# A two-layer hybrid decoder trunk on eight cores: the attention fold of layer 0 moved ahead of the convolution, and layer 1's weights stored in bf16 in their first pass

**Trace summary.** One profiled execution on the slowest core, in us unless ns is written; L12 is line 12 of the kernel. 1 busy time (PEld: TensorE's weight loads), 2 busy tenths in 40 slices (PEclk: granted clock), 3 DMA queues, 4 the chain that ended last, 5 costly groups with the idle time before them and its releaser, 6 DMA issues.

```text
span 3278.6 us, 50343 instructions; the slowest of 8 cores (3265.4 to 3278.6 us)
## 1 busy us (share of the span) xinstructions
PE 3163.8 (96%) x15954; PEld 1508.1 (46%) x16240; DVE 1763.6 (54%) x2906; ACT 1372.8 (42%) x2772; POOL 310.9 (9%) x434
## 2 busy tenths in 40 slices
PE   6789999899999999999999999999999999999998
PEld 2435544444454444544445444454445444454443
DVE  6755426864357533675456743486445753367433
ACT  3455313664137521574216731276413752157421
POOL 1221111121002000020000200011000200002000
PEclk9999999999999999999999999999999999999999
DMA  7976995768854221547867222343336422152211
GB/s 181 174 158 127 205 211 157 184 122 154 173 181 168 78 78 65 167 117 158 196 203 240 78 78 77 94 139 128 109 121 179 171 78 78 65 164 94 83 74 63
DMA packets 234368, 440.06 MB, mean 134 GB/s; under 512 B 112800, under 2 KB 126368, under 8 KB 233888
## 3 DMA queue, kind: packets, MB, share of 16 engines
q1 hardware_dynamic: 211200, 347.68, 32.5%
q0 software_dynamic: 22912, 89.14, 16.8%
HBM read 432.56 MB, written 100.66 MB: 163 GB/s over the span
## 4 chain that ended last, share of the span: by engine, by line
PE 87%; DMA 4%; ACT 3%; issue 3%; DVE 3%; DVEq 0%; SPq 0%; ACTq 0%; POOLq 0%
PE ps L412 49%; PE ps L681 27%; PE ps L588 6%; DMA ybc<-arena 2%; PE ps L481 2%; ACT arena L841 1%; PE ps L627 1%; DMA arena<-xT 1%; PE ps L608 1%; DMA arena<-wts 1%; ACT arena L741 1%; DMA arena<-ybc 1%; DVE arena L1238 1%; DVE arena L365 0%; PE ps L520 0%
## 5 line engine op out<-in xcount | busy, mean ns | idle before, releaser
L412 PE MATMUL ps<-arena 128*128 128x512 bf16 x8087 | 1804.7, 380 | 19.8 <-DVE arena L1111 4.3
L412 PEld LDWEIGHTS ps<-arena 128*128 128x128 bf16 x8256 | 806.1, 98 | 979.0 <-issue 26.7
L681 PE MATMUL ps<-arena 128*128 128x512 bf16 x4016 | 883.4, 379 | 4.2
L1286 DVE TENSOR_TENSOR arena<-arena 128x512 bf16<-128x512 f32 x512 | 354.3, 692 | 505.2 <-ACT arena L937 505.2
L681 PEld LDWEIGHTS ps<-arena 128*128 128x128 bf16 x4096 | 400.7, 98 | 482.4
L937 ACT ACTIVATE arena<-ps 128x512 f32<-128x512 f32 x512 | 305.5, 597 | 553.4 <-PE ps L412 543.2
L741 ACT ACTIVATE arena<-arena 128x512 bf16<-128x512 f32 x392 | 240.0, 619 | 692.6 <-DVE arena L1317 679.6
L1030 DVE TENSOR_TENSOR arena<-arena 128x512 f32<-128x512 f32 x392 | 268.4, 689 | 149.3 <-ACT arena L741 146.8
L1315 DVE TENSOR_TENSOR arena<-ps,arena 128x512 f32<-128x512 f32 x128 | 88.4, 691 | 418.5 <-PE ps L681 418.5
L588 PE MATMUL ps<-arena 128*128 128x512 bf16 x992 | 234.5, 379 | 1.7
L887 ACT ACTIVATE arena<-arena 128x512 bf16<-128x512 f32 x256 | 184.4, 720 | 115.4 <-DVE arena L1238 112.1
(11 more groups left out here) (85 smaller groups left out, 1656.0 us busy)
## 6 DMA issues: line engine op xcount, KB each, us to landing
arena<-wtb SPq DMA_DIRECT2D x244, 512.0 KB, 4.2
arena<-wts POOLq DMA_DIRECT2D x156, 512.0 KB, 11.0
arena<-xT SPq DMA_DIRECT2D x80, 512.0 KB, 9.0
wtb<-arena SPq DMA_DIRECT2D x78, 512.0 KB, 11.4
arena<-wbf SPq DMA_DIRECT2D x60, 480.0 KB, 4.8
arena<-waq SPq DMA_DIRECT2D x32, 512.0 KB, 9.8
arena<-wvw SPq DMA_DIRECT2D x32, 512.0 KB, 6.9
outT<-arena SPq DMA_DIRECT2D x32, 512.0 KB, 4.3
```

The source lines that it names most:

```text
L412: ins = e.matmul(ps, lhsT=w3[:, k, jj * 128:(jj + 1) * 128], rhs=rhs(k), start=(k == 0), stop=(k == 7))
L681: ins = e.matmul(ps, lhsT=wk(p, 128)[:, k % 16, :], rhs=part(hid, k, s), start=(k == 0), stop=(k == 31))
L1286: e.tensor_tensor(out=part(hid, cc * 4 + j, s), in0=t.full, in1=t.full, op=ALU.mult).then_inc(hidd.hit(*key), 1)
```

**Old kernel.**

| what | value |
|---|---|
| time, median of 3 runs | 3281.0 us (3278.28 to 3707.43) |
| the profiled execution's own time | 3280.11 us |
| its span on the slowest core (core 4) | 3278.6 us; the eight cores 3265.4 to 3278.6 us |
| mean granted clock, by core | 0.992 to 0.994 |
| TensorE (PE) busy | 3163.8 us, 96% |
| weight load of TensorE (PEld) busy | 1508.1 us, 46% |
| VectorE (DVE) busy | 1763.6 us, 54% |
| ScalarE (ACT) busy | 1372.8 us, 42% |
| GpSimd (POOL) busy | 310.9 us, 9% |
| DMA moved | 440.06 MB, mean 134 GB/s |

**Reference program.**

```python
D_MODEL, BATCH, SEQ, DEPTH = 1024, 8, 4096, 2
D_A, D_B, K_A, K_B = 512, 512, 3, 31
N_MEM, N_XHEADS, XHEAD_DIM, D_FF = 256, 4, 256, 4096
...
def mixer_block(u, w_in, conv_a_w, conv_b_w, conv_b_bias, ln_b_g, ln_b_b, w_out):
    z = jnp.einsum("bsd,de->bse", u, w_in)
    b_a, c_a, h_a, v_b, g_b = jnp.split(z, [D_A, 2 * D_A, 3 * D_A, 3 * D_A + D_B], axis=-1)
    y_a = b_a * causal_dwconv(c_a * h_a, conv_a_w)
    glu = v_b * jax.nn.sigmoid(g_b)
    cb = causal_dwconv(glu, conv_b_w) + conv_b_bias
    y_b = jax.nn.silu(layer_norm(cb, ln_b_g, ln_b_b))
    return jnp.einsum("bse,ed->bsd", jnp.concatenate([y_a, y_b], axis=-1), w_out)

def memory_cross_attention(q_in, m, w_q, w_kv, w_xo):
    q = (q_in @ w_q), 4 heads of 256;  k, v = split(m @ w_kv), 4 heads of 256, 256 memory tokens
    p = softmax(q k^T / sqrt(256));  return (p v) @ w_xo
...
def reference(x, mem, ...):
    h = x
    for l in range(DEPTH):
        h = h + mixer_block(rms_norm(h, norm_mix_g[l]), ...)
        h = h + memory_cross_attention(rms_norm(h, norm_x_g[l]), rms_norm(mem, norm_mem_g[l]), ...)
        h = h + jnp.square(relu(rms_norm(h, norm_ffn_g[l]) @ w_up[l])) @ w_down[l]
    return rms_norm(h, final_g)
```

**Change tried.** In pass 0 the fold of layer 0 now stands between gates and taps, in the order of the loads and in the programs of all five engines; the memory's norm is computed within the gates, its scaling for layer 0 on VectorE within the gates too, and the products are stored right after the GLU's transfers. The bands of layer 0 are built in other places: 0 and 1 at the end of the fold, 2, 3, 4 and 6 around the taps, 5 on GpSimd. All weights of layer 1 are now stored in bf16 in pass 1; before, its FFN's 32 weights were cast from f32 in passes 1 and 3 and stored in pass 3. In the diff the lines that only replace `cc in BP` by `cc in BP[l]` are left out.

```diff
@@ -33,10 +33,9 @@
 GC = 3
 NT = (NG + GC - 1) // GC
 BD = (2, 4, 6)
-BP = (7, 9)
+BP = ((5, 7, 9), (7, 9))
 NST = 12
-BANDS_AT = ({(0, 3): (0,), (1, 0): (1, 2), (1, 1): (3,), (1, 2): (4,), (1, 3): (5, 6)},
-            {(0, 2): (0,), (0, 3): (1,), (1, 0): (2,), (1, 1): (3,), (1, 2): (4,), (1, 3): (5, 6)})
+BANDS_AT = {(0, 2): (0,), (0, 3): (1,), (1, 0): (2,), (1, 1): (3,), (1, 2): (4,), (1, 3): (5, 6)}
 RING = 10
 SLOT = 2048
 NLAG = NM * PH
@@ -132,7 +131,7 @@
 def weight(n, nlayers, c):
 
     l, ti = n % nlayers, n // nlayers
-    return ("f" if ti <= (l > 0 and c >= C_UP) else "w"), l * NW_L + c
+    return ("w" if ti else "f"), l * NW_L + c
 
 
 def load_order(ntiles, nlayers):
@@ -148,13 +147,14 @@
     for n in range(ntiles * nlayers):
         l = n % nlayers
         b = l * NWB_L
-        seq += [weight(n, nlayers, c) for c in (C_G, C_V, C_G + 1, C_V + 1, C_C, C_H)]
-        seq += [("c", l * NT + i) if n < nlayers else ("b", b + W_CONV + i) for i in range(NT)]
-        seq += [weight(n, nlayers, c) for c in (C_B, C_C + 1, C_H + 1, C_B + 1)]
+        seq += [weight(n, nlayers, c) for c in (C_G, C_V, C_G + 1, C_V + 1)]
         if n == 0:
             for hd in range(4):
                 seq += kv(0, hd) + (prod(0, hd - 1) if hd else [])
             seq += prod(0, 3)
+        seq += [weight(n, nlayers, c) for c in (C_C, C_H)]
+        seq += [("c", l * NT + i) if n < nlayers else ("b", b + W_CONV + i) for i in range(NT)]
+        seq += [weight(n, nlayers, c) for c in (C_B, C_C + 1, C_H + 1, C_B + 1)]
         seq += [weight(n, nlayers, C_OUT + i) for i in range(4)]
         seq += [("b", b + W_AQ + i) for i in range(4)]
         seq += [("b", b + W_VW + i) for i in range(4)]
@@ -341,7 +341,7 @@
         cast_early = list(range(C_UP))
         saved_at = {c: place_of[("f", c)][0] for c in range(C_UP, C_K)}
         if ntiles > 1:
-            saved_at.update({l * NW_L + c: place_of[("f", l * NW_L + c)][c >= C_UP] for l in range(1, nlayers) for c in range(C_K)})
+            saved_at.update({l * NW_L + c: place_of[("f", l * NW_L + c)][0] for l in range(1, nlayers) for c in range(C_K)})
 
         def stored(kind, cid):
             return st[store_at[(kind, cid)] % NST]
...
@@ -442,8 +442,10 @@
                                 chan(n - 1, "fin", 1, accb[1])
                         for jj in range(2):
                             in_group("V", n, w[2 * jp + 1], jj, s, 2 * jp + jj)
-                        if (s, jp) == (0, 0) and n == 0:
+                        if (s, jp) == (0, 1) and n == 0:
                             chan_next(0, 1)
+                        if (s, jp) == (1, 0) and n == 0:
+                            mem_norm()
                 for jp in range(2):
                     free(w[2 * jp:2 * jp + 1], ("G", n, 1, 2 * jp + 1))
                     free(w[2 * jp + 1:2 * jp + 2], ("V", n, 1, 2 * jp + 1))
@@ -454,8 +456,6 @@
                     for jj in range(2):
                         in_group("C", n, sc, jj, s, 2 * jp + jj)
                         in_group("H", n, sh, jj, s, 2 * jp + jj)
-                        if n == 0 and (jp, s, jj) == (1, 0, 0):
-                            norm_sums(n)
                 free((sc, sh), ("H", n, 1, 2 * jp + 1))
 
             def conv(n):
@@ -503,7 +503,7 @@
                 for s in range(NS):
                     for jj in range(2):
                         in_group("B", n, p, jj, s, 2 * jp + jj)
-                if jp == 0 and n:
+                if jp == 0:
                     norm_sums(n)
                 free((p,), ("B", n, 1, 2 * jp + 1))
 
@@ -695,15 +695,13 @@
             q.wait_ge(ini, "ones")
             for n in range(NP):
                 gates(n)
+                if n == 0:
+                    fold(0)
                 taps(n, 0)
-                if n == 0:
-                    mem_norm()
                 conv(n)
                 gate_b(n, 0)
                 taps(n, 1)
                 gate_b(n, 1)
-                if n == 0:
-                    fold(0)
                 attend(n)
                 up(n)
                 down(n)
@@ -963,13 +961,13 @@
                 if n == 0:
                     q.wait_ge(vld, 0)
                     chan(("R", 0, "mix", 0), RA[0], None)
+                    gate_in(0, 0, 0)
+                    gate_in(0, 0, 1)
                     for c in range(8):
                         q.wait_ge(xa[4 + c // 2], 0)
                         square(-1, "N", 1, c, h[1].c(c), RA[1])
-                        if c in (2, 5):
-                            gate_in(0, 0, c // 3)
                     chan(("R", 0, "mix", 1), RA[1], None)
-                    for s, j in ((0, 2), (0, 3), (1, 0), (1, 1), (1, 2), (1, 3)):
+                    for s, j in ((0, 2), (0, 3), (1, 0), (1, 1)):
                         gate_in(0, s, j)
                     for c in range(8):
                         q.wait_ge(mld[c // 4], 0)
@@ -977,19 +975,19 @@
                             q.wait_ge(ac, -1, "N", 1, 7)
                         e.activation(out=sqs[c // 2].full[:, (c % 2) * NMEM:(c % 2 + 1) * NMEM], in_=memf[c // 4].c(c % 4),
                                      func=AF.Square).then_inc(sqd.hit("M", c), 1)
+                    q.wait_ge(full, "M")
+                    e.activation(out=rmem.full, in_=psums[7][:, 0:NMEM], func=AF.Ln, scale=1.0 / D, bias=vcol(V_EPS)).then_inc(rr.hit("ln", "M"), 1)
+                    q.wait_ge(rr, "ln", "M")
+                    e.activation(out=rmem.full, in_=rmem.full, func=AF.Exp, scale=-0.5).then_inc(rr.hit("M"), 1)
+                    gate_in(0, 1, 2)
+                    gate_in(0, 1, 3)
+                    fold(0)
                 else:
                     gates(n)
                 touch(AF.Ln)
                 taps(n)
-                if n == 0:
-                    q.wait_ge(full, "M")
-                    e.activation(out=rmem.full, in_=psums[7][:, 0:NMEM], func=AF.Ln, scale=1.0 / D, bias=vcol(V_EPS)).then_inc(rr.hit("ln", "M"), 1)
-                    q.wait_ge(rr, "ln", "M")
-                    e.activation(out=rmem.full, in_=rmem.full, func=AF.Exp, scale=-0.5).then_inc(rr.hit("M"), 1)
                 conv(n)
                 swish_and_taps(n)
-                if n == 0:
-                    fold(0)
                 touch(AF.Ln)
                 attend(n)
                 up(n)
@@ -1047,13 +1045,24 @@
                 e.scalar_tensor_tensor(out=h[s].c(c), in0=h[s].c(c), scalar=vcol(V_FINAL + c), in1=RC[s].full, op0=ALU.mult,
                                        op1=ALU.mult).then_inc(fin.hit(n, s, c), 1)
 
+            def mem_scale(l):
+                q.wait_ge(rr, "M")
+                for c in range(8):
+                    e.scalar_tensor_tensor(out=memn[l].c(c), in0=memf[c // 4].c(c % 4), scalar=vcol(l * NV_L + V_MEM + c),
+                                           in1=rmem.full, op0=ALU.mult, op1=ALU.mult).then_inc(mn.hit(l, c), 1)
+
             def gates(n):
                 for s in range(NS):
                     for j in range(4):
                         gate_out(n, s, j)
-                        if n < nlayers:
-                            for cc in BANDS_AT[n > 0].get((s, j), ()):
+                        if 0 < n < nlayers:
+                            for cc in BANDS_AT.get((s, j), ()):
                                 build_band(q, n, cc)
+                        if (n, s, j) == (0, 1, 1):
+                            mem_scale(0)
+                        if (n, s, j) == (0, 0, 1):
+                            for c in range(8):
+                                add_square(-1, "N", 1, c)
                         if (s, j) == (0, 1):
                             for c in range(8):
                                 if n == 0:
@@ -1091,18 +1100,28 @@
                                 in1=tmps[c_tile[("C", n, s, j)]].full, op=ALU.mult).then_inc(chv.hit(*key), 1)
 
             def taps(n):
+                def band(*ccs):
+                    for cc in ccs:
+                        build_band(q, n, cc)
+
+                if n == 0:
+                    band(2, 3)
                 taps1(n, 0, 0)
                 taps1(n, 0, 1)
                 taps2(n, 0, 0)
+                if n == 0:
+                    band(4)
                 taps1(n, 1, 0)
                 taps2(n, 0, 1)
                 taps1(n, 1, 1)
+                if n == 0:
+                    band(6)
                 taps2(n, 1, 0)
                 if n < nlayers:
-                    build_band(q, n, 8)
+                    band(8)
                 taps2(n, 1, 1)
                 if n < nlayers:
-                    build_band(q, n, 10)
+                    band(10)
 
             def conv_out(n, cc):
                 key = ("cw", n, cc)
@@ -1227,6 +1246,8 @@
                     kv(l, hd)
                     if hd > 0:
                         prod(l, hd - 1)
+                build_band(q, 0, 0)
+                build_band(q, 0, 1)
                 prod(l, 3)
 
             def resid(n, stage, s, m):
```

(42 more changed lines are left out.)

**Forecast.** The prediction took TensorE as the bound nearly everywhere except the first 200 us, where weights arrive as f32 and the DMA casts them. Its sum was 3281 - 14 + 1 = 3268 us, range 3252 to 3282.

**Outcome.** Slower: a run takes 0.7% more time than it did.

| | before | after |
|---|---|---|
| median of 5 runs | 3281.0 us (3278.28 to 3707.43) | 3305.04 us (3302.63 to 3884.75) |
| ratio to before | | 1.007, 95% interval 1.0056 to 1.0084 |
| span of the eight cores in the profiled execution | 3265.4 to 3278.6 us | 3290.6 to 3303.5 us |
| mean granted clock | 0.992 to 0.994 | 0.986 to 0.990 |

In some executions one die or both ran slower at a lower clock: the medians include them, the ratios and all comparisons of cores leave them out. The change costs about 24 us. Core by core the spans grew by 16.9 to 35.7 us, 24.4 us on average, so one core of each trace is enough for most readings: core 4, the slowest before, and core 1, the slowest after.

What follows compares the result with a forecast made beforehand.

Steps and rivals of the forecast that it cites:

- The term for the stores: Layer 1's first FFN in pass 1: 32 new stores, 51 us over some 240 us, DMA share about 1; charged 1 us.
- the one for the first pass: Pass 0: output projection starts 14 us earlier, from 16 us of idle DMA less 2 us lost to the tail.
- the ring's slots absorb most: Layer 1's first FFN: the ring's slots take up most of the new stores' 51 us, leaving 1 us.
- its strongest way to the other side: New stores overfill the queues, weights come late and cost 25 us; ends at 3292 us; no chance of its own given.
- The price of a cast weight: First pass: one cast weight costs the DMA 3.2 us, so four more, 13 us, fit into the idle stretch.
- the idle stretch: First pass, 30 to 60 us: DMA busy only 0.47, so 16 us of transfer time go unused.
- where the projection starts: First pass: output projection begins at 194.12 us, after a weight load of 16.76 us that ends the fold's chain.
- Layer 1's second FFN gained nothing, as predicted: Layer 1's second FFN: TensorE busy 59.74 of 60 us, so removing 32 stores and the casting gains nothing.

**Why the prediction was wrong.**

The forecast was 3268 us: 14 us gained in pass 0 (layer 0 of the first tile of tokens) by filling an idle stretch of the DMA, 1 us lost to new stores in the FFN of pass 1 (layer 1 of the same tile). Measured were 3305 us, 24 us slower than before and outside the range of 3252 to 3282 us. The term for the stores was mis-sized by more than 20 us, the one for the first pass by more than 10.

**The main cause: the stores in pass 1 filled the DMA engines and held up SyncE's queue, and the next tile's x came late, which cost some 25 us.** The prediction counted 51 us of new stores in that FFN, saw that the share would rise to about 1, and then wrote that the ring's slots absorb most, and charged 1 us. That step failed. In the kernel before, the DMA engines were busy 0.82 of the 180 us from 720 to 900; after, 1.01. The slots did hold: between 450 and 1000 us TensorE waited for a weight once, 0.9 us (at most 1.7 us on any core). What didn't hold was the rest of SyncE's queue. Its program has, in FFN down, stores, then bf16 loads into slots that these stores must first leave, then the loads of the next tile's x. A store landed after a median of 22.2 us and one held the queue for 36.5 us; the last of x was issued at 911 us instead of 888 us before the change. VectorE needs it in the midst of FFN down, and TensorE stood still for 22.7 us on the slowest core, 21.8 to 26.4 us on all eight. From 920 to 940 us TensorE's granted clock was 0.50, the lower of its two levels (1.2 GHz of 2.4), after it had stood idle: 48 matmuls took 12.96 us instead of 48 x 0.216 = 10.4 us (32 of them take 6.91 us at full clock). These 22.7 + 2.6 = 25.3 us, less the 1 to 2 us that the earlier fold gained, are about the measured 24 us.

What shows it: the new stores alone, with the fold in its old place, gave a ratio to before of 1.009 (1.0075 to 1.0106) and the same wait of 24 us; the moved fold alone, with these weights stored in pass 3 as before, gave 1.0004 (0.9981 to 1.0027) and no such wait. The prediction had named stores that overfill the queues as its strongest way to the other side, at 3292 us, but left it outside its range. Its price of 25 us came out; its mechanism, weights that come late, did not. The prediction took the ring of weights as the only thing that can come late.

**Is it the order or the volume?** Both take part; how much of the loss belongs to each is not shown.

- With x put ahead of the stores, at the same share of 1.01, the wait for x vanished, and TensorE waited 8.5 to 15.0 us for the GLU's transfers in the next pass instead. About a third of the loss came back on the six cores with a clock of 0.99 or more (a median of 3288 us against 3296 us after the change and 3273 us with the fold alone), and none of it in the ratio (1.0105), in three of whose four runs some cores had a lower clock.
- That FFN also has 14 casts of other weights from f32 to bf16, within DRAM, on GpSimd's queue. With these moved ahead of the FFN, and all of SyncE's order kept, the share from 860 to 900 us was 0.82 to 0.89 instead of 1.02 to 1.05. The same load behind the same stores then waited 9 to 11 us instead of 35 to 37 us, and x came in time. But from 680 to 860 us the engines were full, and TensorE waited 18.2 us in all for weights, so that the time stayed at 3303 us, and the FFN's end, where x was now in time, had itself been delayed by that wait.
- With the 14 casts taken out of the pass, the share fell to 0.86, the landing of a store to 11.9 us, TensorE had no wait between 700 and 960 us, and the time was 3291.5 to 3294.4 us in most runs. This run also took the six bf16 loads that wait for a store's slot off SyncE's queue, so it can't tell which of the two freed x.

So a fuller set of DMA engines makes a store land later, and the order in the queues decides who is late for it. The second run speaks for the fill as the larger part, but no run thinned the traffic of this FFN with SyncE's order kept and nothing crowded elsewhere. Pass 0 has a share just as high without any wait; a window after the change, core 1 (its length, busy us of PE, PEld, DVE, ACT, POOL, clock, DMA share, GB/s):

```profile
420.00:480.00 60.00, 60.00 (x280) 27.20 (x278) 17.31 (x25) 5.68 (x9) 5.27 (x10) 1.00 1.04 218
```

There the queues hold weights and stores alone, with the ring's ten slots ahead of TensorE, and no x is loaded. That this is the difference was argued, not tried.

The Trainium skill, page "DMA: Bandwidth & Descriptors", section "Issuing engines are not separate DMA queues", says that transfers started by the scalar, sync or gpsimd engine all end up on the same 16 DMA engines and interleave there. This case agrees: 26 stores on SyncE's queue lengthened the landing of GpSimd's weight loads from 8.4 to 12.9 us, and in the run without the 14 casts on GpSimd's queue SyncE's stores landed in 11.9 instead of 22.2 us.

**The first pass gained 1 to 2 us instead of 14.** The price of a cast weight (3.2 us) and the idle stretch were read rightly: from 30 to 60 us the share rose from 0.47 to 0.93. The step that failed is from DMA time used to time saved. Before, TensorE had taps, convolution and B projections to do while the fold's sixteen weights came in; only the last of them were late, a wait of 14.9 us from 156 us on. After, the fold comes straight behind the gates and nothing covers its weights: TensorE waits 16.3 us from 90 us on. The fold's wait and the start of the output projection (L627), the kernel before (core 4) and after (core 1):

```profile
170.87 3.57 PE L537 MATMUL ps<-arena 128*128 128x256 bf16 x16 [14.91 <-DMA arena<-wts]
184.43 1.89 PE L627 MATMUL ps<-arena 128*128 128x512 bf16 x8 [1.73 <-DMA arena<-wts]
```

```profile
106.32 3.57 PE L537 MATMUL ps<-arena 128*128 128x256 bf16 x16 [16.25 <-DMA arena<-wts]
187.81 12.25 PE L627 MATMUL ps<-arena 128*128 128x512 bf16 x56
```

The prediction also misread where the projection starts: it took 194.12 us from the chain of waits, but that is its last piece, and the weight load of 16.76 us ahead of it was one of the projection's own. It began at 184.4 us and ran with gaps to 201.0 us. Idle DMA time comes back later, too: at 200 to 220 us the share is 0.10, where the kernel before had 0.47. And the work that was put behind the fold is now more exposed: TensorE waited 4.9 and 1.2 us for bands and 4.2 us for the norm sums, with a clock of 0.85 from 150 to 180 us; before, it was 1.6 and 1.0 us for bands and 4.4 us for VectorE to empty PSUM in the convolution. After, the output projection begins at 187.8 us, runs without a gap and is done at 199.9 us; the same instruction of the first attention comes only 0.6 to 3.9 us earlier on the eight cores, and 1.0 us on average with the fold alone (cores 0 to 3 and 7). Part of the new wait is an order on SyncE: the fold's first products were ready, but their stores, which free slots for the next weights, stood behind GLU transfers that took 19.8 us of the chain of waits. In a kernel with the fold alone moved, putting these stores first shrank the wait from 17.0 to 11.3 us.

**Layer 1's second FFN gained nothing, as predicted.** TensorE was busy there all the time with casts and stores (59.74 of 60 us on core 4) as it is without them (60.00 on core 1), while the DMA share fell from 0.85 to 0.30. The change took transfers out of a pass that had room and put them into one that had little.

What stays open: how the wait in pass 1 splits between fill and order, how it would behave with fewer stores (no run cut their number), and how far the clock, rather than the weights, holds back the first pass.

**What to carry to other kernels.**

Before work is moved to a stretch of the DMA, multiply out its share there: 0.82 of 180 us and 26 stores of 1.6 us make 1.05 (1.01 was measured), and at that share the weights, casts and x in the stretch landed later than at 0.82 (a weight in 12.9 instead of 8.4 us). Then go through everything that the in-order queues hold in that stretch, not only the weights that the ring protects: next inputs, round trips through DRAM, loads that wait for a store to leave their slot. Transfers are worth removing where TensorE waits for them; where it is busy all the time, as in layer 1's second FFN here, moving them away gains nothing and can lose elsewhere. Idle DMA time at one spot is no gain unless the loads it takes were the last thing that TensorE waited for, and unless something still covers them.

**What the runs showed of the hardware.**

- A store of 0.52 MB from SBUF to DRAM landed in a median of 11.9 us at a DMA share of 0.86, and of 22.2 us at 1.01, with single ones holding their slot for 36 us. So the time to landing nearly doubled between these two shares, in two kernels that differ in more than the share; the bytes moved were the same, 199 and 198 GB/s. The prediction had counted throughput alone.
- Three arrangements at a share of about 1 gave three victims: one wait of 22.7 us for x, 15.0 us in two waits for the GLU's transfers, and 18.2 us in four waits for weights.
